# Third block of a fused kernel: order of the attention weighting and scans, gate and weight of the recurrence in one step, squares added over chunks by GpSimd

**Profiler page.** How to read it: one execution, slowest core, us unless ns; L and a number is a source line. 1 busy time by engine, 2 the same in 40 slices (tenths; PEclk the granted TensorE clock), 3 DMA queues, 4 the chain that set the end, 5 groups by cost and what they waited for, 6 DMA issues and landing times.

```text
span 1457.1 us, 27981 instructions
## 1 busy us (share of the span) xinstructions
PE 1257.2 (86%) x10502; PEld 641.1 (44%) x10503; DVE 475.2 (33%) x1128; ACT 203.5 (14%) x461; POOL 45.3 (3%) x80
## 2 busy tenths in 40 slices
PE   7999999999998999865879888797999888879665
PEld 6857577665674434322323333342344333334222
DVE  1525424344476533221213222222322312223112
ACT  1212012120253221010101001111101101101001
POOL 0000000001010000000000000000000000000000
PEclk9999999999999999988999999999999999999888
DMA  9812174121731759999999999999799999999996
GB/s 354 317 58 88 59 255 148 58 88 57 240 146 59 303 231 383 427 429 428 429 428 429 428 429 427 427 427 428 293 416 422 429 427 430 427 429 428 428 429 262
DMA packets 61842, 466.31 MB, mean 320 GB/s; under 512 B 6512, under 2 KB 10348, under 8 KB 37100
## 3 DMA queue, kind: packets, MB, share of 16 engines
q1 hardware_dynamic: 58620, 462.07, 76.8%
q0 software_dynamic: 624, 2.10, 0.4%
q10 hardware_dynamic: 2560, 1.60, 0.4%
HBM read 464.71 MB, written 1.05 MB: 320 GB/s over the span
## 4 chain that ended last, share of the span: by engine, by line
PE 63%; DMA 31%; issue 3%; DVE 3%; ACT 0%; SPq 0%; ACTq 0%; POOLq 0%; DVEq 0%; POOL 0%
DMA ring<-in_w_up_dram 25%; PE bank L1281 18%; PE bank L874 11%; PE bank L881 8%; PE bank L1291 6%; PE bank L1047 3%; DMA x_mem<-in_w_up_dram 3%; PE bank L1299 2%; DMA ring<-in_w_down_dram 2%; PE bank L1308 2%; PE bank L1262 1%; PE bank L1201 1%; PE bank L1226 1%; PE bank L1419 1%; PE bank L1097 1%
## 5 line engine op out<-in xcount | busy, mean ns | idle before, releaser
L1281 PE MATMUL bank<-ring,mem 128*32 128x512 f32 x2848 | 388.9, 652 | 137.2 <-DMA ring<-in_w_up_dram 103.0
L1281 PEld LDWEIGHTS bank<-ring,mem 128*32 128x32 f32 x2848 | 119.6, 118 | 365.2 <-issue 359.5
L874 PE MATMUL bank<-ring 128*128 128x256 f32 x768 | 168.5, 380 | 0.0
L1291 PE MATMUL bank<-ring,mem 128*32 128x256 f32 x2560 | 155.2, 383 | 8.6 <-DMA ring<-in_w_down_dram 8.6
L874 PEld LDWEIGHTS bank<-ring 128*128 128x128 f32 x768 | 145.2, 190 | 21.1 <-issue 1.7
L828 ACT ACTIVATE const<-bank 64x512 f32<-64x512 f32 x48 | 28.6, 595 | 818.2 <-PE bank L1281 818.2
L881 PE MATMUL bank<-ring 128*128 128x512 f32 (+2 forms) x320 | 123.9, 545 | 4.3 <-DVE ring L1567 4.3
L1291 PEld LDWEIGHTS bank<-ring,mem 128*32 128x32 f32 x2560 | 75.3, 109 | 77.2 <-issue 24.3
L2215 DVE TENSOR_TENSOR mem<-bank,const 128x256 f32<-128x256 f32 x48 | 20.6, 429 | 268.7 <-PE bank L1262 268.7
L2223 DVE TENSOR_SCALAR mem<-bank 64x512 f32<-64x512 f32 x48 | 32.8, 683 | 218.6 <-PE bank L1281 218.6
L881 PEld LDWEIGHTS bank<-ring 128*128 128x128 f32 x320 | 61.9, 196 | 60.2 <-issue 51.6
(11 more groups left out here) (382 smaller groups left out, 1017.9 us busy)
## 6 DMA issues: line engine op xcount, KB each, us to landing
ring<-in_w_gate_dram SPq DMA_DIRECT2D x64, 2048.0 KB, 30.6
ring<-in_w_up_dram SPq DMA_DIRECT2D x54, 2048.0 KB, 28.1
ring<-in_w_down_dram SPq DMA_DIRECT2D x53, 2048.0 KB, 27.3
ring<-in_w_in_dram SPq DMA_DIRECT2D x19, 2048.0 KB, 11.6
x_mem<-in_w_down_dram SPq DMA_DIRECT2D x11, 2048.0 KB, 23.7
x_mem<-in_w_up_dram SPq DMA_DIRECT2D x10, 2048.0 KB, 31.7
ring<-in_w_out_dram SPq DMA_DIRECT2D x6, 2048.0 KB, 8.1
ring<-in_w_in_dram SPq DMA_DIRECT2D x2, 1056.0 KB, 8.2
```

The costliest lines, as they stand in the source:

```text
L874: i = mm(b[:, S * j:S * j + S], w[:, k, P * (c + j):P * (c + j + 1)], hT[:, k, :], start=(k == 0), stop=(k == KC - 1))
L1281: i = mm(gate_up_bank(q), xT[:, at:at + T], w[q // 2][:, c, 512 * (q % 2):512 * (q % 2 + 1)], start=False, stop=(h == 1 and c == 3), skip_ ...
L1291: i = mm(YB[quarter[q], 0:QD], hT_sb[:, at:at + T], w[:, c, cols_of[q]], start=(h == 0 and c == 0), stop=(h == 1 and c == 3), skip_group_c ...
```

**Timings so far.**

| | us |
|---|---|
| time, median of 3 runs | 1456.54 (1456.25 to 1458.99) |
| profiled execution: its time / its span in the profile | 1458.98 / 1457.1 |
| TensorE busy over the span | 1257.2 (86%) |
| VectorE busy over the span | 475.2 (33%) |
| GpSimd busy over the span | 45.3 (3%) |
| 425 to 485 us, the stretch of the change: TensorE busy | 55.6 of 60 |
| 600 to 1457 us: share of the time in which the DMA engines move data | 0.98 |

**Reference program.**

```python
def second_block(x, ...):
    xn = rms_norm(x, norm1_g[l])
    h_in = xn @ w_in[l]                       # q, k, v, lru_x, lru_gate
    ...
    attn = block_attention(q, k, v)           # softmax(q k / 8) v, whole sequence
    xc = centred_depthwise_conv(lru_x, conv_w[l], conv_b[l])
    h_f = rglru_direction(xc, ..., False)     # h[t] = a[t] h[t-1] + b[t]
    h_b = rglru_direction(xc, ..., True)      # the same from the other end
    lru = (h_f + h_b) * jax.nn.gelu(lru_gate)
    mixed = jnp.concatenate([rms_norm(attn, attn_out_g[l]), rms_norm(lru, lru_out_g[l])], axis=-1)
    x = x + mixed @ w_out[l]
    x = x + moe_ffn(rms_norm(x, norm2_g[l]), ...)   # 32 experts, 4 for each token
    return rms_norm(x, final_g)
```

**Modification.** TensorE: the first two matmuls of the last projection half are set before the wait for the turned queries and keys; the first chunk of the second pair of attention channels is multiplied after the last product with v; each step of the first recurrence half waits for its own chunk; each sum of squares reads one chunk that GpSimd has added up from four. GpSimd makes those sums, two adds for each of attention and recurrence. VectorE: the first weighting is set before the last row maxima, three scans instead of two before the last copy of attention, the weighting of the router matrix behind the recurrence, and the recurrence's gate and weight are multiplied in one instruction for each chunk, ahead of the gated value that the squares need.

```diff
--- before.py
+++ after.py
@@ -361,6 +361,7 @@
         rows0_turned, hT0_ready, w2q_ready, stacked_ready = (sem(n) for n in ("rows0_turned", "hT0_ready", "w2q_ready", "stacked_ready"))
         logitsT_ready, logitsT_out, exp_ready, zeroed = (sem(n) for n in ("logitsT_ready", "logitsT_out", "exp_ready", "zeroed"))
         out_done = sem("out_done")
+        squares_paired, squares_added = sem("squares_paired"), sem("squares_added")
         ex = {n: sem("ex_" + n) for n in
               ("sel", "xs", "xs_out", "xt", "xt_out", "g", "uc", "gc", "eg", "h", "ht", "ht_out", "hs", "y", "y_out", "sum", "added",
                "selg", "gt", "gt_out", "bsel", "bias", "out", "weighted")}
@@ -578,6 +579,11 @@
             load(bias[0:E, :], ins["b_gate_2"][0], bias_in)
             load(bias[E:2 * E, :], ins["b_up_2"][0], bias_in)
             load(bdown[:, :], ins["b_down_2"][0], bdown_in)
+            for n, sq in enumerate((sqA, sqL)):
+                pool.wait_ge(act_res, DEPTH * RES_L + SQUARE_RES[n])
+                pool.tensor_tensor(sq[:, 0:2, :], sq[:, 0:2, :], sq[:, 2:4, :], ALU.add).then_inc(squares_paired, 1)
+                pool.wait_ge(squares_paired, n + 1)
+                pool.tensor_tensor(sq[:, 0, :], sq[:, 0, :], sq[:, 1, :], ALU.add).then_inc(squares_added, 1)
             power2(4)
             power2(2)
             pool.memset(y_sb, 0.0).then_inc(zeroed, 1)
@@ -867,10 +873,10 @@
             def slot_cols(slot, n):
                 return ring[:, slot, 0:KC * n].rearrange("p (k n) -> p k n", n=n)
 
-            def project_T(b, w, c, n=2):
-
-                for j in range(n):
-                    for k in range(KC):
+            def project_T(b, w, c, cols=(0, 1), ks=range(KC)):
+
+                for j in cols:
+                    for k in ks:
                         i = mm(b[:, S * j:S * j + S], w[:, k, P * (c + j):P * (c + j + 1)], hT[:, k, :],
                                start=(k == 0), stop=(k == KC - 1))
                 return i
@@ -1165,10 +1171,13 @@
                     for c in range(TC):
                         i = tp(b[:, S * n + P * c:S * n + P * (c + 1)], qk[:, c, 2 * ch:2 * ch + 2, :], ident)
                 i.then_inc(tr_ready, 1)
+            b, w = pj2(15), slot_cols(3, IN2_GROUPS[3][1])
+            project_T(b, w, 2, (0,), range(2))
             pe.wait_ge(tr_used, tr_n[0])
             scores2(0)
             scores2(1)
-            group2(3, "T", 14, (1,))
+            project_T(b, w, 2, (0,), range(2, KC))
+            project_T(b, w, 2, (1,)).then_inc(pj_ready, 1)
 
             def turn2(pair):
                 pe.wait_ge(probs_ready, DEPTH * 4 + pair + 1)
@@ -1193,13 +1202,12 @@
 
             w = [slot_cols(4, 512), slot_cols(5, 512)]
 
-            def attn_rows(ks, first, chunks=range(TC)):
-                pe.wait_ge(y2_ready, 1 if first else 2)
+            def attn_rows(ks, chunks=range(TC)):
+                pe.wait_ge(y2_ready, 1 if ks[0] in (0, 2) else 2)
                 for c in chunks:
-                    for n, k in enumerate(ks):
+                    for k in ks:
                         for h in range(2):
-                            i = mm(PJ[2 * c + h][:, :], yT[:, k, P * c:P * (c + 1)], w[h][:, k, :],
-                                   start=(first and n == 0), stop=(not first and n == 1))
+                            i = mm(PJ[2 * c + h][:, :], yT[:, k, P * c:P * (c + 1)], w[h][:, k, :], start=(k == 0), stop=(k == 3))
                 return i
 
             turn2(0)
@@ -1212,17 +1220,20 @@
             arrived(4, DEPTH * in_loads[4] + 1)
             arrived(5, DEPTH * in_loads[5] + 1)
             pe.wait_ge(pj_used, DEPTH * PJ_L + 16)
-            attn_rows((0, 2), True, (0,))
+            attn_rows((0, 2), (0,))
             out2(2)
             turn2(3)
-            attn_rows((0, 2), True, (1,))
+            attn_rows((0,), (1,))
             out2(3)
-            attn_rows((1, 3), False).then_inc(out_ready, 1)
+            attn_rows((2,), (1,))
+            attn_rows((1, 3)).then_inc(out_ready, 1)
 
             def lru_rows(n):
 
                 c, h = n // 2, n % 2
                 for k in range(4, 8):
+                    if n == 0:
+                        pe.wait_ge(lru_ready, k - 3)
                     i = mm(LB[n][:, :], yT[:, k, P * c:P * (c + 1)], w[h][:, k, :], start=(k == 4), stop=(k == 7))
                 i.then_inc(out_ready, 1)
 
@@ -1230,15 +1241,13 @@
             assert sums is LB[3]
 
             def square_sums(s, sq):
-                pe.wait_ge(act_res, DEPTH * RES_L + SQUARE_RES[s])
+                pe.wait_ge(squares_added, s + 1)
                 for c in range(TC):
-                    for k in range(LC):
-                        i = mm(sums[:, 2 * s + c:2 * s + c + 1], sq[:, k, P * c:P * (c + 1)], ones[:, 0:1], start=(k == 0),
-                               stop=(k == LC - 1), skip_group_check=True)
+                    i = mm(sums[:, 2 * s + c:2 * s + c + 1], sq[:, 0, P * c:P * (c + 1)], ones[:, 0:1], start=True, stop=True,
+                           skip_group_check=True)
                 return i
 
             square_sums(0, sqA)
-            pe.wait_ge(lru_ready, 1)
             lru_rows(0)
             square_sums(1, sqL).then_inc(tr_ready, 1)
             lru_rows(1)
@@ -2025,36 +2034,38 @@
             turned2(1)
             normalise2(2)
             out2(1)
-            maxima2(3)
             v.wait_ge(pj_used, DEPTH * PJ_L + 16)
             v.wait_ge(tr_used, n_tr[0])
             weighted(ao, "attn_g", (0, 2), 0, y2_ready)
+            maxima2(3)
             act_done(4)
             one_minus_a2(1)
             turned2(2)
             normalise2(3)
-            v.wait_ge(wr_in, 16)
-            st.go(tt(wr[:, :, :], wr[:, :, :], bc(col("norm2", 0, KC), E), ALU.mult))
             out2(2)
             v.wait_ge(xc_ready, 2)
             recurrence(0)
             turned2(3)
-            scans(0, (0, 1))
+            scans(0, (0, 1, 2))
             b = tr2()
             r, c = HD * (3 % 2), 3 // 2
             arg2(v.tensor_copy(ao[r:r + HD, c:c + 3:2, :], b[r:r + HD, :].rearrange("p (j s) -> p j s", j=2)))
             v.wait_ge(act_arg, DEPTH * ARG_L + 11)
             v.sem_inc(tr_used, 1)
             weighted(ao, "attn_g", (1, 3), 0, y2_ready)
-            scans(0, (2, 3))
+            scans(0, (3,))
             recurrence(1)
             scans(1, range(LC))
             lru = gate[0][0]
             st.wait()
             st.do(tt(lru[:, :, :], lru[:, :, :], gate[1][0][:, :, :], ALU.add))
+            for c in range(LC):
+                i = stt(out=yT[:, 4 + c, :], in0=lru[:, c, :], scalar=col("lru_g", c), in1=gel[:, c, :], op0=ALU.mult, op1=ALU.mult)
+                i.then_inc(lru_ready, 1)
+            v.wait_ge(lru_ready, LC)
             arg2(tt(lru[:, :, :], lru[:, :, :], gel[:, :, :], ALU.mult))
-            v.wait_ge(act_arg, DEPTH * ARG_L + 12)
-            weighted(lru, "lru_g", range(LC), 4, lru_ready)
+            v.wait_ge(wr_in, 16)
+            st.go(tt(wr[:, :, :], wr[:, :, :], bc(col("norm2", 0, KC), E), ALU.mult))
 
             b = tr2()
             powered(ts(small[:, 0:4], b[:, 0:4], 1.0 / LRU, NORM_EPS, ALU.mult, ALU.add))
```

**Predicted.** TensorE sets the third block's pace, with short waits for VectorE; the stream behind is bound by transfers. Gains 0.4 + 1.2 + 0.9 + 2.8 less a 0.9 wait give 4.4 us: 1452.2 us, between 1450.2 and 1454.6.

**Effect.** About level: a run takes 0.16% less time than it did.

| | us |
|---|---|
| before, median of 20 runs | 1457.47 (1454.59 to 1460.38) |
| changed, median of 20 runs | 1455.29 (1453.72 to 1456.80) |
| ratio | 0.9984, 95% interval 0.9977 to 0.9990: 1.5 to 3.4 us faster |
| profiled execution of the changed kernel: time / span | 1454.26 / 1452.1 |

What follows compares the result with a forecast made beforehand.

Steps and rivals of the forecast that it cites:

- what is saved in the stretch reaches the end whole: Third block to the kernel's end: the transfer-bound stream behind the weight queue starts earlier by the whole 4.4 us saved.
- the wait of the weight queue for the output rows' slots: Queue of expert weights: it waits 45.7 us for these slots, so an earlier third block starts the stream earlier.
- the sums of squares: Between the recurrence's row products: two sums of 1.84 us fall to about 0.46 each, removing 2.8 us.
- 0.9 on for a wait: TensorE ahead of the second sum: it would wait about 0.9 us for GpSimd's adds of the second squares.
- an estimate of 2.4: GpSimd's adds of the second squares, 512 then 256 elements: 2.4 us, at twice its copy's time per element.
- the slowing beside the scans: Recurrence: GpSimd's adds run at 12 ns an element beside VectorE's scans, taking 9 us instead of 2.4.
- the weighting of 1.14 us: Recurrence: products waited for its end; the first weighted chunk now comes more than 1 us ahead of that.
- The two projection matmuls in the wait ahead of the scores: TensorE's 0.78 us wait: two matmuls of 0.43 us fill it, counted as 0.4 us with VectorE nearly busy.
- The weighting ahead of the row maxima: Ahead of the first attention rows: TensorE's second wait, 1.22 us, goes; 1.2 us gained.
- The attention rows held back behind the last head pair: Ahead of the last attention rows: 1.8 us of rows cover VectorE's copy and weighting; 0.9 of 1.56 us gained.
- The rival: GpSimd's slowed adds hold back three quarters of the recurrence's rows; time 1459 us; chance of slower 0.07.

**Why the prediction was wrong.**

The direction and the place were right: the order of TensorE, VectorE and GpSimd around the attention rows and the recurrence made that stretch 3.83 us shorter, 3.67 of them up to the end of the attention rows, where TensorE's waits of 0.78, 1.22 and 1.56 us are gone. This is the cause of the gain; the kernel became faster by 2.2 us (1457.47 to 1455.29; ratio 0.9984, interval 0.9977 to 0.9990). The forecast was 4.4 us, 1452.2, in a range that ended at 1454.6.

**The step that failed: that what is saved in the stretch reaches the end whole.** It was argued from the wait of the weight queue for the output rows' slots, and up to the last expert's last product it held on the mean: that product starts 3.8 us earlier in the changed kernel, over two traces each, while the time from the stretch to it spreads by 2.7 us between the two traces of the kernel before (958.6 and 955.9) and is 957.2 and 957.0 in the changed one. Behind that start a part of the gain was lost to TensorE's clock. The product takes 1.93 us and the two additions 1.5 where the granted clock is 1.00 (2.4 GHz); in the two traces of the changed kernel the mean granted clock there was 0.69 and 0.56, part of the time at 1.2 GHz, and the product took 3.43 and 2.99 us. From its start to the end of the kernel that makes 14.2 and 14.8 us, against 14.3 (clock 0.61) and 12.7 (clock 1.00) before: 1.0 us lost on the mean. With 1.50 us of matmuls that nobody reads put into TensorE's wait of 2.19 us ahead of the product, the clock was 1.00 in both kernels, that last part took 12.7 us in both, and the kernels differed by 3.4 us (1453.30 and 1456.66) instead of 2.2. The filler took 1.1 us off the kernel before (1457.79 to 1456.66 on one chip) and about 2 off the changed one (1455.29 and 1455.59 to 1453.30, on other chips). The main cause of the shortfall, as far as these runs show it, is this lower clock in the last product, which costs the changed kernel about 2 us and the kernel before about 1. The page of the kernel before had the hint: TensorE's clock is below full in the last three of the 40 slices, where the last product lies.

```profile
PEclk9999999999999999988999999999999999999888
```

The Trainium skill, "TensorE: Matmul & The Clock Gate", Part 1, has it that the throttled clock is the default state and that activity releases it. The filled wait agrees, with 1.93 us against 3.43; one trace of the kernel before had 1.93 us without a filler too, behind a wait of 2.20 us.

What stays open is why the lower clock meets that product more in the changed kernel: one of two traces of before was spared it, neither of the changed kernel's. The loss seen in the traces is 1.0 us, that in the times 1.6 (3.8 less 2.2); the rest was not traced. Two variants of the changed kernel speak against a fixed loss: with both sums of squares back on TensorE the last product took 2.63 us, and with only the attention's sum back 3.19, the lower clock again, yet they were 3.9 and 5.8 us faster than the kernel before on their chip, as much as or more than their stretches gained (3.68 and 5.03). There the kernel before took 1458.65, 1.2 us more than in the 20 runs, and it was not traced. As the changed kernel without the filler was not run beside the filled ones, a difference between chips may also have a part in the 3.4 us.

**A term that was mis-sized: the sums of squares.** The forecast took 2.8 us off for fewer matmuls and 0.9 on for a wait, 1.9 in all; it measured 0.16. The sums shrank nearly as forecast, from 1.84 to 0.5 and 0.61 us; from the start of a sum to the rows behind it TensorE spent 1.71 us each before, and 0.63 and 0.47 after, so 2.3 us were saved instead of 2.8. GpSimd's adds of the recurrence's squares took 2.0 us beside an estimate of 2.4. But the adds of the attention's squares ran beside VectorE's scans, which took 4.16 us instead of 2.44. All behind the scans came 1.7 us later: the gated sum, its square, GpSimd's second adds, and TensorE waited 1.98 us for them, not 0.9. With both sums back on TensorE the scans took 2.44 us again and the stretch was 0.15 us longer than in the changed kernel, so the part of the change with GpSimd is worth 0.15 us. With only the recurrence's squares on GpSimd, after the scans, the wait was gone, and the stretch was 1.20 us shorter than in the changed kernel. The prediction had named the slowing beside the scans only as a way for the adds to become slow; it was the scans that did. It had also read the kernel before wrongly in saying that the products waited for the weighting of 1.14 us: that ended at 468.05, and the first of them started at 468.32, right behind the sum and without a wait; no term of the sum hung on it.

```profile
466.61 1.84 PE L1236 MATMUL bank<-const,x_mem 128*128 128x1 f32 x16
468.32 3.68 PE L1226 MATMUL bank<-ring 128*128 128x512 f32 x8
```

The Trainium skill, "SBUF — State Buffer", "Who interferes with whom", states that a VectorE instruction with two SBUF inputs contends with a GpSimd instruction that reads SBUF, over a pair of ports that only one of them holds at a time. The trace agrees in size: the longest scan took 1928 ns, 1.27 more than the shortest, next to an add of 1.28 us.

**Terms that came out larger.** The two projection matmuls in the wait ahead of the scores brought 0.74 us where 0.4 was counted, as VectorE's next copy had waited 0.60 us for TensorE in the kernel before. The weighting ahead of the row maxima brought 1.38 us (1.2 forecast). The attention rows held back behind the last head pair brought 1.55 us (0.9): the whole wait of 1.56 us went, as 1.8 us of rows covered it. These three give 3.67 us instead of 2.5 and hid the mis-sized sums: the stretch came to 3.83 us beside 4.4.

**The rival.** GpSimd's adds at 12 ns an element and 1459 us did not come: beside the scans they took 2.5 and 3.9 ns an element (1.28 us for 512, 1.00 for 256), undisturbed 2.5 and 2.9 (1.26 and 0.73).

**What to carry to other kernels.**

Work that is given to GpSimd has a price on VectorE: before moving an add there, look which two-input instructions of VectorE it will lie beside, and set it where VectorE is idle. A gain of a few microseconds ahead of a long stream of transfers must be followed to the last instruction: the products behind the last transfer can run at the lower clock, and here that made the last product 1.1 to 1.5 us longer in the changed kernel. Where the times of one kernel spread by 3 to 6 us, measure a stretch from a mark inside it: three pairs of traces gave 3.81 to 3.83 us, while the times gave 1.8 to 2.2.

**What the runs showed of the hardware.**

- One scan of VectorE over 256 elements went from 0.66 to 1.93 us beside an add of GpSimd over 512 elements, though by the records the scan had begun 0.10 us before the add; the four scans together lost 1.72 us to adds that took 2.28.
- 84 matmul records of one column in a row, with no gap, ran at a mean granted clock of 0.61: 15.04 us, 179 ns each, instead of 115 ns in the kernel before (1.84 us for 16).
- With 1.50 us of matmuls in a wait of 2.19 us the clock of the next product was 1.00 in both kernels, one trace each. Without them it was 1.00 in one of four traces, and 0.56 to 0.69 over product and additions in the others, behind waits of 2.19 and 2.20 us alike.
